# State-space tables built inside the convolution stage, further experts' weights gathered in thirds, and more x1 buffers in the output stage

**Profile.** One profiled execution on the slowest core, in us unless ns is written; L12 is line 12 of the kernel. 1 busy time (PEld: TensorE's weight loads), 2 busy tenths in 40 slices (PEclk: granted clock), 3 DMA queues, 4 the chain that ended last, 5 costly groups with the idle time before them and its releaser, 6 DMA issues. The chain is left out here.

```text
span 1694.1 us, 23465 instructions; the slowest of 8 cores (1657.0 to 1694.1 us)
## 1 busy us (share of the span) xinstructions
...
## 2 busy tenths in 40 slices
...
GB/s 175 201 125 90 82 111 104 109 112 82 88 112 111 110 109 113 118 230 248 186 78 31 172 203 195 187 198 202 233 203 190 176 183 203 211 223 45 208 335 239
DMA packets 63002, 268.14 MB, mean 158 GB/s; under 512 B 27083, under 2 KB 27851, under 8 KB 49191
## 3 DMA queue, kind: packets, MB, share of 16 engines
...
## 5 line engine op out<-in xcount | busy, mean ns | idle before, releaser
L1597 PE MATMUL p_gup<-s_xT,s_wsl 128*128 128x256 bf16 x3072 | 349.3, 275 | 2.5 <-DVE s_xT L1568 2.5
L1597 PEld LDWEIGHTS p_gup<-s_xT,s_wsl 128*128 128x128 bf16 x3072 | 304.0, 99 | 53.3 <-issue 7.8
L1617 PE MATMUL p_dnp<-s_wsl,s_hid 128*128 128x512 bf16 x768 | 199.8, 400 | 56.9 <-ACT s_yo L1524 56.2
L1548 DVE TENSOR_TENSOR s_hid<-p_gup,s_sgs 128x512 bf16<-128x512 f32 x96 | 65.1, 690 | 206.1 <-ACT s_sgs L1511 204.1
L1426 POOL DMA_INDIRECT ys_scr<-s_yo,s_yrow_i x96 | 112.9, 1177 | 123.4 <-DVE s_yo L1561 102.4
L1617 PEld LDWEIGHTS p_dnp<-s_wsl,s_hid 128*128 128x128 bf16 x768 | 69.7, 100 | 162.6 <-issue 110.0
L1235 POOL DMA_INDIRECT s_w_out_b<-n_scr,s_xrow_i x96 | 100.9, 1051 | 79.2 <-PE p_tpx L1577 48.8
L561 PE MATMUL p_cps<-s_gluB,s_diag 128*128 128x512 bf16 x496 | 111.1, 385 | 12.4 <-DVE s_diag L539 12.4
L1511 ACT ACTIVATE s_sgs<-p_gup 128x512 f32<-128x512 f32 x96 | 55.7, 595 | 192.8 <-PE p_gup L1597 192.8
L1506 ACT CAST s_wsl<-s_wf 128x2560 bf16<-128x2560 f32 x32 | 74.4, 2326 | 133.7 <-DMA s_wf<-w,s_wrow_i 127.5
L1542 DVE CAST s_wsl<-s_wf 128x3584 bf16<-128x3584 f32 x32 | 64.7, 2022 | 111.8 <-DMA s_wf<-w,s_wrow_i 111.8
...
## 6 DMA issues: line engine op xcount, KB each, us to landing
...
```

Of the source, the lines that this page charges most:

```text
L1548: dve.tensor_tensor(t.hid[j % 2][:, 2 * q:2 * q + 2, :], t.gup[:, 2 * q:2 * q + 2, 256:512], t.sgs[:, 2 * q:2 * q + 2, :], ALU.mult).then_ ...
L1597: ins = pe.matmul(t.gup[:, n, x * 256:(x + 1) * 256], w[:, x * 4096 + k * DE + n * 128:x * 4096 + k * DE + (n + 1) * 128], t.xT[j % 2][:, ...
L1617: ins = pe.matmul(t.dnp[h][:], t.hid[j % 2][:, k, s * 128:(s + 1) * 128], w[:, W13 + k * D + h * 512:W13 + k * D + (h + 1) * 512], start=( ...
```

**Starting point.**

| stretch, us | holds | TensorE | VectorE | ScalarE | GpSimd | clock | DMA share, GB/s |
|---|---|---|---|---|---|---|---|
| 397 to 480 | state-space tables | 26.10 | 65.83 | 19.51 | 50.89 | 0.61 | 0.71, 92 |
| 480 to 592 | state loop | 42.08 | 98.81 | 27.86 | 77.54 | 0.59 | 1.01, 111 |
| 592 to 700 | state-space outputs, gate | 69.88 | 36.09 | 39.19 | 21.88 | 0.80 | 0.91, 108 |
| 700 to 850 | output stage | 120.57 | 91.43 | 60.57 | 2.79 | 0.84 | 0.80, 207 |
| 1590 to 1694 | final mix | 66.08 | 63.07 | 33.34 | 0.00 | 0.85 | 0.83, 278 |

**Computes.**

```python
mod = silu(c) @ w_ada + b_ada                          # six modulation vectors
n = rms_norm(x, g_norm_mix) * (1 + sc1) + sh1
proj = n @ w_in
ys = ssm_mixer(proj[..., :512], ...)                   # h_t = A h_{t-1} + B u_t, y = Re(C h) + D u, GELU, GLU
yc = conv_mixer(proj[..., 512:], ...)                  # a * sigmoid(g), depthwise conv, layer norm, silu
x = x + gt1 * (concat(rms_norm(ys), rms_norm(yc)) @ w_out)
n2 = rms_norm(x, g_norm_ffn) * (1 + sc2) + sh2
x = x + gt2 * hier_moe(n2, ...)                        # group top-1, then top-2 of its 8 experts
# expert e: (silu(n2 @ w1[e]) * (n2 @ w3[e])) @ w2[e], weighted
y = rms_norm(x, g_final)
```

**Modification.** The preparation of the state-space tables moves into the convolution stage: VectorE and ScalarE make the parameters behind the convolution's diagonal matrices, and TensorE's transposes and products are cut into 24 units of four, two of them behind each of the taps m = 1 to 3 of blocks 1 to 4. The tables keep their place in memory until the state-space stage ends. The state-space stage starts with the angles of steps 0 and 1, made on GpSimd, and then the rest of the weight casts; these are 28 in all, 14 of them in the convolution. A further expert's weights are gathered in thirds into two buffers, one gather and one cast in every step, each gather two steps ahead of its cast. In the output stage x1 has five buffers instead of three, and x four, in memory that the state-space input no longer needs. The final stage loads 16 of the 17 x1 tiles itself instead of 14.

```diff
-HROW = WROW // 2
+PROW = WROW // 3
 NOROW = 16384.0
 NOTOK = 1048576.0
-NCOPY = 15
+NCOPY = 14
 L = 8
...
-    return j >= 3 and j % 3 == 1
+    return 3 <= j < 3 * NCOPY + 3 and j % 3 == 1
...
+def prep_params_act(act, c, t):
+    act.wait_ge(t.prm_ld, 64)
+    act.activation(t.dt, t.ldt, AF.Exp).then_inc(t.dt_ready, 1)
+    act.wait_ge(t.xd_ready, 1)
+    act.activation(t.magd[:], t.xd, AF.Exp).then_inc(t.mag_ready, 1)
+    act.wait_ge(t.fd_ready, 1)
+    act.activation(t.sn, t.fd[:], AF.Sin, scale=TURN).then_inc(t.trig_ready, 1)
+    act.wait_ge(t.mag_ready, 1)
+    act.activation(t.fabs, t.fd[:], AF.Abs).then_inc(t.abs_ready, 1)
+    act.wait_ge(t.abs_ready, 1)
+    act.activation(t.cs, t.fabs, AF.Sin, scale=-TURN, bias=c.halfpi[:, :]).then_inc(t.trig_ready, 1)
+
+
+def prep_unit_pe(pe, c, t, n):
+
+    gc, u = n // UNITS_GC, n % UNITS_GC
+    W, Wq = t.W[gc % 2], t.Wq[gc % 2]
+    if n == 0:
+        pe.wait_ge(t.cs_ready, 1)
+    pe.wait_ge(t.W_ready, 2 * gc + 2)
+    if n >= 3:
+        g, v = (n - 3) // UNITS_GC, (n - 3) % UNITS_GC
+        if v < 2:
+            pe.wait_ge(t.wp_taken, 4 * g + 2 * v + 2)
+        elif v < 4:
+            pe.wait_ge(t.wq_taken, 4 * g + 2 * (v - 2) + 2)
+        else:
+            pe.wait_ge(t.T_taken, 2 * g + v - 4 + 1)
+    bank = t.pb[n % 3]
+    for x in range(4):
+        dd = 4 * (u % 2) + x
+        to = bank[:, x * 128:(x + 1) * 128]
+        if u < 4:
+            ins = pe.transpose(to, (W if u < 2 else Wq)[:, dd].rearrange("p g i -> p (g i)"), c.ident[:])
+        else:
+            cs = t.cs0[:, gc * 8:(gc + 1) * 8, :].rearrange("p g i -> p (g i)")
+            ins = pe.matmul(to, W[:, dd].rearrange("p g i -> p (g i)"), cs, start=True, stop=(dd > 0))
+            if dd == 0:
...
+def prep_take_act(act, t, gc):
+
+    if gc == 0:
+        act.wait_ge(t.mask_ld, 48)
+    for u in range(2):
+        n = UNITS_GC * gc + u
+        act.wait_ge(t.unit_ready, n + 1)
+        for r in range(2):
+            act.activation(t.WP[:, gc, r, 4 * u:4 * u + 4, :], t.pb[n % 3][:].rearrange("p (d s) -> p d s", d=4), AF.Copy, scale=t.par[:, r:r + 1]).then_inc(t.wp_taken, 1)
+
+
+def prep_take_dve(dve, t, gc):
+
+    for u in range(2, 6):
+        n = UNITS_GC * gc + u
+        ds = slice(4 * (u % 2), 4 * (u % 2) + 4)
+        bank = t.pb[n % 3][:].rearrange("p (d s) -> p d s", d=4)
+        dve.wait_ge(t.unit_ready, n + 1)
+        if u < 4:
+            for r in range(2):
+                dve.tensor_scalar(t.WQ[:, gc, r, ds, :], bank, t.par[:, r:r + 1], None, ALU.mult).then_inc(t.wq_taken, 1)
+        else:
+            dve.tensor_tensor(t.T[:, gc, ds, :], bank, t.blk[:].unsqueeze(1).to_broadcast([128, 4, 128]), ALU.mult).then_inc(t.T_taken, 1)
+
+
...
+CONV_HALVES = 14
 
 
 def conv_pool(pool, d, c, t):
-    cast_halves(pool, d, c, 0, 13)
+    cast_halves(pool, d, c, 0, CONV_HALVES)
...
+    prep_params_act(act, c, t)
     for bi in range(5):
         conv_evac_act(act, c, t, bi, 0)
         if bi >= 1:
             conv_mean_act(act, c, t, bi - 1)
         conv_evac_act(act, c, t, bi, 1)
         if bi >= 1:
+            prep_take_act(act, t, bi - 1)
             conv_silu_act(act, c, t, bi - 1)
         conv_evac_act(act, c, t, bi, 2)
         conv_evac_act(act, c, t, bi, 3)
@@ -505,6 +683,7 @@
...
+    ssm_params_dve(dve, c, t)
+    ssm_weights_dve(dve, c, t, 0)
+    ssm_weights_dve(dve, c, t, 1)
     for bi in range(5):
         conv_norm_dve(dve, c, t, bi)
+        if bi < 4:
+            prep_take_dve(dve, t, bi)
         conv_merge_dve(dve, c, t, bi)
+        if bi < 2:
+            ssm_weights_dve(dve, c, t, bi + 2)
 
...
             conv_taps_pe(pe, c, t, bi, m)
+            if bi >= 1:
+                prep_unit_pe(pe, c, t, UNITS_GC * (bi - 1) + 2 * (m - 1))
+                prep_unit_pe(pe, c, t, UNITS_GC * (bi - 1) + 2 * (m - 1) + 1)
...
 def ssm_pool(pool, d, c, t):
     own = t.pool_own
+    pool.wait_ge(t.cidx_ld, 16)
+    ssm_angles_pool(pool, c, t, 0)
+    pool.memset(t.Hst[:, :, 0:1], 0.0).then_inc(t.h_zero, 1)
+    ssm_angles_pool(pool, c, t, 1)
     pool.dma_start(out=t.wgl[:], in_=d.I["w_glu"].rearrange("p (k n) -> p k n", k=4)).then_inc(t.wgl_ld, 16)
+    cast_halves(pool, d, c, CONV_HALVES, 2 * NCOPY)
     pool.memset(t.CC[:], 0.0).then_inc(own.sem, own.up())
-    n_zero = own.n
-    pool.memset(t.Hst[:, :, 0:1], 0.0).then_inc(t.h_zero, 1)
-    pool.wait_ge(t.cidx_ld, 16)
-    pool.wait_ge(t.fd_ready, 1)
-    ssm_angles_pool(pool, c, t, 0)
-    ssm_angles_pool(pool, c, t, 1)
-    cast_halves(pool, d, c, 13, 2 * NCOPY)
-    pool.wait_ge(t.pow_ready, 1)
-    pool.wait_ge(t.cs_ready, 1)
-    pool.wait_ge(own.sem, n_zero)
     for s in range(2, 8):
         ssm_angles_pool(pool, c, t, s)
         if s < 6:
@@ -695,24 +873,8 @@
 
...
-    act.wait_ge(t.prm_ld, 64)
-    act.activation(t.dt[:], t.ldt[:], AF.Exp).then_inc(t.dt_ready, 1)
-    act.wait_ge(t.xd_ready, 1)
-    act.activation(t.magd[:], t.xd[:], AF.Exp).then_inc(t.mag_ready, 1)
-    act.wait_ge(t.fd_ready, 1)
-    act.activation(t.sn[:], t.fd[:], AF.Sin, scale=TURN).then_inc(t.trig_ready, 1)
-    act.wait_ge(t.mag_ready, 1)
-    act.activation(t.fabs[:], t.fd[:], AF.Abs).then_inc(own.sem, own.up())
-    act.wait_ge(own.sem, own.n)
-    act.activation(t.cs[:], t.fabs[:], AF.Sin, scale=-TURN, bias=c.halfpi[:, :]).then_inc(t.trig_ready, 1)
-    act.wait_ge(t.mask_ld, 48)
     ssm_tables_act(act, c, t, 0)
-    for gc in range(4):
-        act.wait_ge(t.wT_ready, gc + 1)
-        for r in range(2):
-            act.activation(t.WP[:, gc, r, :, :], t.ps[:, 0:2, :].rearrange("p b (d s) -> p (b d) s", s=128), AF.Copy, scale=t.par[:, r:r + 1]).then_inc(t.wp_taken, 1)
-        if gc == 1:
-            ssm_tables_act(act, c, t, 1)
+    ssm_tables_act(act, c, t, 1)
...
-    pe.wait_ge(t.cs_ready, 1)
-    for gc in range(4):
-        ssm_prep_pe(pe, c, t, gc)
-    pe.wait_ge(t.wp_taken, 8)
-    pe.wait_ge(t.wq_taken, 8)
...
     R = tile_rows(i)
-    w = i % 3
+    w = i % 5
     pi = 0 if i < 16 else 1
-    if i >= 3:
-        dve.wait_ge(t.x1_st[w], 16 * (i // 3))
-        dve.wait_ge(t.std_ready, i - 2)
-        dve.wait_ge(t.n2_ready, i - 2)
+    if i >= 5:
+        dve.wait_ge(t.x1_st[w], 16 * (i // 5))
+        dve.wait_ge(t.std_ready, i - 4)
+        dve.wait_ge(t.n2_ready, i - 4)
     for h in range(2):
         hs = slice(h * 512, (h + 1) * 512)
         dve.wait_ge(t.mo_ready, 2 * i + h + 1)
         dve.tensor_tensor(t.x1[w][0:R, hs], t.mo[(i % 2) * 2 + h][0:R, :], t.gt1[pi][0:R, hs], ALU.mult).then_inc(t.mo_used, 1)
     dve.wait_ge(t.mo_used, 2 * i + 2)
-    dve.wait_ge(t.xt_ld[w], 16 * (i // 3 + 1))
...
-def gather_wf(pool, d, m, o, h):
-
-    pool.indirect_dma_start(out=m.wf[:], out_offset=None, in_=d.I["w123"].rearrange("r (h n) -> (r h) n", h=2),
-                            in_offset=bass.IndirectOffsetOnAxis(ap=m.wrow_i[:, h, o:o + 1], axis=0), bounds_check=m.w_bound, oob_is_err=False).then_inc(m.wf_ld, 16)
+def gather_wf(pool, d, m, n):
+
+    o, h = n // 3, n % 3
+    pool.indirect_dma_start(out=m.wf[n % 2][:], out_offset=None, in_=d.I["w123"].rearrange("r (h n) -> (r h) n", h=3),
...
     for j in range(NJ):
-        if j % 3 == 0:
-            o = j // 3
-            pool.wait_ge(t.wf_act, 2 * o + 1)
-            pool.wait_ge(t.wf_dve, 2 * o + 1)
-            gather_wf(pool, d, m, o, 1)
-        if j % 3 == 1 and j // 3 + 1 < 16:
-            o = j // 3
-            pool.wait_ge(t.wf_act, 2 * o + 2)
-            pool.wait_ge(t.wf_dve, 2 * o + 2)
-            gather_wf(pool, d, m, o + 1, 0)
+        if j + 2 < NJ:
+            pool.wait_ge(t.wf_act, j + 1)
+            pool.wait_ge(t.wf_dve, j + 1)
+            gather_wf(pool, d, m, j + 2)
...
-def wf_half(j):
-
-    return None if j % 3 == 2 else (j // 3, j % 3)
-
-
-def slot_free(eng, t, o):
-
-    j = 3 * o + 2
+def slot_free(eng, t, n):
+
+    j = n // 3 * 3 + 2
     if j >= NB:
-        eng.wait_ge(t.dn_ready, 4 * (j - NB + 1))
+        if n % 3 < 2:
+            eng.wait_ge(t.gu_ready, 2 * (j - NB + 1))
+        else:
+            eng.wait_ge(t.dn_ready, 4 * (j - NB + 1))
 
 
 def moe_act(act, d, c, t, m):
     moe_T_act(act, t, 0)
     for j in range(NJ):
-        if wf_half(j):
-            o, h = wf_half(j)
-            act.wait_ge(m.wf_ld, 16 * (2 * o + h + 1))
-            slot_free(act, t, o)
-            w = slice(0, CAST_ACT * 512)
-            act.copy(m.wsl[(3 * o + 2) % NB][:, h * HROW + w.start:h * HROW + w.stop], m.wf[:, w]).then_inc(t.wf_act, 1)
+        act.wait_ge(m.wf_ld[j % 2], 16 * (j // 2 + 1))
+        slot_free(act, t, j)
+        act.copy(m.wsl[(j // 3 * 3 + 2) % NB][:, j % 3 * PROW:j % 3 * PROW + CAST_ACT], m.wf[j % 2][:, 0:CAST_ACT]).then_inc(t.wf_act, 1)
         for q in range(2):
...
-            pe.wait_ge(t.wf_act, 2 * (j // 3) + 2)
-            pe.wait_ge(t.wf_dve, 2 * (j // 3) + 2)
+            pe.wait_ge(t.wf_act, j)
+            pe.wait_ge(t.wf_dve, j)
...
-            if i >= 3:
+            if i >= 1:
...
```

(190 more changed lines are left out.)

116 lines of the change are left out of this document (36 added, 80 removed).

**Outcome.** Slower: a run takes 4.0% more time than it did.

The kernel after takes 1770.36 us (median of 4 runs, 1761.34 to 1776.13), the kernel before 1699.12 us in the runs beside it: a ratio of 1.0404, 95% interval 1.034 to 1.0467. The change made the kernel slower by 4%, where 1636 us were forecast.

The account below looks back on a forecast made before the run. Two stages decide: the expert stage, paced by TensorE waiting for ScalarE's evictions, and the state-space preparation, alone for 90 us. Gains 40 + 20 + 5 - 4 = 61 us give 1636 us, range 1596 to 1672.

Parts of the forecast that it names:

- the price of the preparation inside the convolution: Convolution: 100 added products, 12 us, plus a late first normalisation behind the parameters, were to cost 20 us in all.
- the sum: Whole kernel: expert stage 40, state-space net 20, output stage 5, less 4 for the last stage, gives 61 us gained.
- The expert stage: Expert stage: gathers in thirds, two steps ahead, take back 40 of TensorE's 56 us of waits for ScalarE's evictions.
- The state loop: State-space stage: moving the 90 us preparation leaves some 30 us; the loop ends only about 40 us earlier.
- The small terms: Output stage: x1 store waits of 17.6 us fall by about 5; last stage: 1 MB more loaded costs 4 us.
- The sentence on how it could end slower: Gathers still late, stalling ScalarE and VectorE; convolution, waiting for tables, grows beyond the state-space gain: about 1710 us; slower 0.03.

**Why the prediction was wrong.**

**The main cause.** The kernel was slower because the eleven loads that the state-space preparation reads (four of parameters, four of matrices, three of constants, of 1 to 256 KB) were moved to the moment at which GpSimd begins to issue 14 weight casts of 1.5 MB. On the shared transfer engines the loads crawled beside the casts: the last of the four parameter loads landed 70.8 us and the last of the four matrix loads 201.1 us after its issue, where they took 2.8 and 5.9 us when the casts were held back until the loads had landed. VectorE stood 60 and 128 us for them with the convolution's normalisation behind these waits in its order, ScalarE and TensorE with it, and the convolution took 376 us instead of 185. With nothing changed but that the casts wait for the loads, the kernel went from 1.040 of the time before to 0.949 (1770.4 and 1601.6 us).

**The step that failed** is the price of the preparation inside the convolution, forecast at 20 us (12 us of products and a late first normalisation). It was 191.5 us. The work itself was priced well: with the loads landed first the convolution grew by 16.9 us. What the sum left out is that a preparation moves together with its inputs: it has no term for the loads. In the kernel before these were issued after the casts of the convolution had drained, and VectorE stood 10.8 us for the parameters and not at all for the matrices. In the new place the transfer engines were full. The rest of the sum erred on the low side: with the loads landed first the whole change gave back 89 us (1690.9 to 1601.6), where 61 were forecast.

The profile before had a warning of it. Its view of the transfers shows two stores of SyncE, the first issued just ahead of the casts and the second in the state-space stage, while casts were under way:

```profile
cc_s<-s_gluST SPq DMA_DIRECT2D x1, 960.0 KB, 12.1
...
st_s<-s_stS SPq DMA_DIRECT2D x1, 256.0 KB, 75.6
```

A quarter of the bytes took six times as long. And the convolution's stretch showed the transfer engines busy 0.92 of the time, 106 GB/s, nearly all of it casts.

**The mechanism.** The loads were not served last, or their time would have followed the casts' bytes. With each cast issued as four transfers of a quarter of the columns, the same bytes ahead of the loads, the matrix load landed after 39.7 us instead of 201.1, and the kernel took 1661 us. In both kernels the two queues went forward packet by packet. Queues with packets, MB and share of the engines' time, between two landings in a row of loads of 256 KB, in the kernel after (376.1 to 410.0 us) and with the casts in quarters (227.3 to 234.6 us):

```profile
q0 software_dynamic: 144, 3.67, 95.6%
q1 hardware_dynamic: 144, 0.26, 4.1%
...
q0 software_dynamic: 137, 0.68, 80.5%
q1 hardware_dynamic: 137, 0.25, 20.7%
```

The Trainium skill's page "DMA: Bandwidth & Descriptors" says in the section "Queues, rings and completion order" that each engine takes its queues in turn and changes only at the end of a packet, of typically 9 to 17 descriptors. The traces agree with the turns; the grain they show is finer for these loads, one of the profile's packets on either side (144 and 144).

**The expert stage: right, and larger than forecast.** Forecast was that gathers in thirds, two steps ahead, give back 40 of the 56 us for which TensorE stood for evictions behind ScalarE's waits. With the gathers in thirds alone put into the kernel before, it took 1633.1 us, 0.967 of before; the stage fell by 45 to 69 us on the eight cores, by 69 on core 6, the slowest of before. In the kernel with the whole change TensorE's waits fell by 49 us, from 56.2 to 7.0, on that core, and the forecast had no term for the clock: without the stalls its granted mean (1 is 2.4 GHz, 0.5 is 1.2) rose from 0.94 to 0.98, and the same products took 15 us less.

**The state loop: right.** It was forecast to end 40 us earlier, counted from the end of the convolution, since GpSimd must make the first angle tables in the open. It ended 50 us earlier, and 45 us with the casts held back. The two parts were each larger than forecast: the first state product came 6 us behind the convolution (90 before, some 30 forecast), since it waits for no angles, and the loop then took 147 us instead of 113. GpSimd was busy for 120 us of it (77.5 before), and ScalarE waited 58.0 us for its angles inside the loop (30.3 before) and 13.1 us ahead of it.

**The small terms.** The output stage with routing gained 3 us against 5 forecast; VectorE's waits of 17.6 us for the x1 stores are gone, but ScalarE now waits 23.2 us for the stores of n2, the normed x1 (0.9 before), and VectorE 6.5 us for x. The last stage didn't lose the 4 us put down for 1 MB more (112.6 and 113.1 us).

**The other side.** The sentence on how it could end slower named the convolution waiting for its tables, at 1710 us together with late gathers, as an unlikely case. The gathers didn't come late (ScalarE's waits for them fell from 127.5 to 41.6 us), and the convolution alone took the kernel past that, to 1770 us. It did wait, but for a reason that the sentence doesn't have: the loads. The chance of 0.03 for a slower kernel was given without a price for transfers beside the casts.
